# Gate tables from bf16 one-hots, with the gate split into three bf16 parts

### What does this kernel compute?

```python
cand_idx = i1[..., :, None] * PEER_NKEYS + i2[..., None, :]     # 128 x 128 experts
idx = take_along_axis(cand_idx, pos, axis=-1)
g = softmax(top, axis=-1)
n_sel = PEER_HEADS * PEER_TOPK                                   # 128 a token
act = gelu(einsum('tkd,td->tk', u_tab[ix], hx))
out = einsum('tk,tkd->td', gx * act, v_tab[ix])
```

### What does the change do?

The indices and the gate are turned into bf16 ahead of the loop. The gate is split into gate1, gate2 and gate3, bf16 each, whose sum is the float32 gate; gate1 is kept in float32 form as well, for ScalarE's scaling. Four bf16 tables of a group are made: the one-hot of the first index, and the one-hot of the second index times each of the three parts. VectorE makes the second and third part by multiplication from the plain one-hot, then ScalarE multiplies the plain one-hot by gate1 in place. The tables lie with the token innermost, so an operand of a product is read at every eighth element. Each token takes three accumulating products in place of one.

```diff
+        selb, gate1, numbers = sb("selb", [P, 2, TE], BF16), sb("gate1", [P, TE], BF16), sb("numbers", [P, P, G], BF16)
+        gate2, gate3 = (sel3[:, 0].bitcast(BF16)[:, i * TE:(i + 1) * TE] for i in range(2))
...
-        one, two = ([g.hT[:, 2 * i + s, 0:G * P].rearrange("p (g c) -> p g c", c=P) for s in range(R)] for i in range(2))
+        tables = [g.hT[:, i, 0:D].bitcast(BF16).rearrange("p (b c t) -> p b c t", b=2, t=G) for i in range(2 * R)]
+        one, first_part, second_part, third_part = ([tables[2 * s + i // 2][:, i % 2] for s in range(R)] for i in range(4))
...
-                act.wait_ge(hot_ready, r * 2 + 1)
+                act.wait_ge(low_ready, r * 2 + 2)
                 for q in range(G):
-                    z = act.activation(one[s][:, q], one[s][:, q], ACT.Identity, scale=sel3[:, 2, r * G + q:r * G + q + 1])
+                    z = act.activation(first_part[s][:, :, q], first_part[s][:, :, q], ACT.Identity, scale=sel3[:, 2, r * G + q:r * G + q + 1])
                 z.then_inc(pair_ready, 1)
+            act.wait_ge(parts_ready, 1)
...
-            numbers = iota[:].unsqueeze(1).broadcast_to([P, G, P])
+            link(dve.tensor_copy(selb[:], sel3[:, 0:2]))
+            link(dve.tensor_copy(gate1[:], sel3[:, 2]))
+            link(dve.tensor_tensor(sel3[:, 1], sel3[:, 2], gate1[:], ALU.subtract))
+            dve.tensor_copy(numbers[:], iota[:].unsqueeze(2).broadcast_to([P, P, G]))
+            link(dve.tensor_copy(gate2, sel3[:, 1]))
+            link(dve.tensor_tensor(sel3[:, 1], sel3[:, 1], gate2, ALU.subtract))
+            dve.tensor_copy(sel3[:, 2], gate1[:])
+            link(dve.tensor_copy(gate3, sel3[:, 1]))
+            dve.sem_inc(parts_ready, 1)
...
-                for i, hot in enumerate((one[s], two[s])):
-                    z = dve.tensor_tensor(hot, numbers, sel3[:, i, r * G:(r + 1) * G].unsqueeze(2).broadcast_to([P, G, P]), ALU.is_equal)
-                    z.then_inc(hot_ready, 1)
+                of_tokens = lambda x: x[:, r * G:(r + 1) * G].unsqueeze(1).broadcast_to([P, P, G])
+                dve.tensor_tensor(first_part[s], numbers[:], of_tokens(selb[:, 1]), ALU.is_equal).then_inc(two_ready, 1)
+                dve.tensor_tensor(one[s], numbers[:], of_tokens(selb[:, 0]), ALU.is_equal).then_inc(one_ready, 1)
+                dve.wait_ge(two_ready, r + 1)
+                for gates, part in ((gate2, second_part[s]), (gate3, third_part[s])):
+                    dve.tensor_tensor(part, first_part[s], of_tokens(gates), ALU.mult).then_inc(low_ready, 1)
...
-                pe.wait_ge(hot_ready, r * 2 + 2)
+                pe.wait_ge(one_ready, r + 1)
+                pe.wait_ge(low_ready, r * 2 + 2)
                 pe.wait_ge(pair_ready, r + 1)
...
-                        mm = pe.matmul(g.ps[2 * (q % 2) + b][:, c * P:(c + 1) * P], one[q % R][:, b * (G // 2) + c], two[q % R][:, b * (G // 2) + c],
-                                       start=True, stop=True)
+                        t = b * (G // 2) + c
+                        for i, part in enumerate((first_part, second_part, third_part)):
+                            mm = pe.matmul(g.ps[2 * (q % 2) + b][:, c * P:(c + 1) * P], one[q % R][:, :, t], part[q % R][:, :, t],
+                                           start=(i == 0), stop=(i == 2))
```

More of the change, by code:

```diff
@@ L1492, in hidden_and_gates @@
         top_ready, exp_done, sel_ready, turned, sel_copied = sem("top"), sem("exp"), sem("sel"), sem("turned"), sem("selc")
-        hot_ready, pair_ready, prod, copied, g_stored = sem("hot"), sem("pair"), sem("prod"), sem("copied"), psem("gst")
+        one_ready, two_ready, low_ready, pair_ready, prod, copied, g_stored = (
+            sem("one"), sem("two"), sem("low"), sem("pair"), sem("prod"), sem("copied"), psem("gst"))
+        parts_ready = sem("parts")
         picked, row_loaded, dots_done, gelu_done, added = sem("picked"), g.hg_rows, sem("dots"), sem("gelu"), sem("added")
@@ L1663, in dots, with lookup_tables @@
                 return n + many
-            def tables():
+            def lookup_tables():
                 dve.tensor_copy(steps.rearrange("p a k h -> p a (k h)"), row_col[:, 0:TOPK].unsqueeze(2).broadcast_to([P, TOPK, P]))
@@ L1724, in _ @@
             dve.wait_ge(small, 32)
-            tables()
+            lookup_tables()
             n = 0
```

### What does the profiler show before the change?

The page is one execution under the profiler, slowest core; times in us unless marked ns, Lnnn a source line. Parts: engine busy times, 40 slices in busy tenths (PEclk is TensorE's granted clock), DMA queues, the critical chain, the costliest instruction groups (busy, mean ns, idle before and its releaser), DMA issues. The chain is left out here.

```text
span 3441.5 us, 50444 instructions
## 1 busy us (share of the span) xinstructions
PE 3295.5 (96%) x17918; PEld 2976.1 (86%) x17918; DVE 2673.5 (78%) x4929; ACT 1265.5 (37%) x2326; POOL 1288.7 (37%) x922
## 2 busy tenths in 40 slices
PE   6989989797999999999999999998999999999998
PEld 4989989554999999999999999998888888888886
DVE  4565247695577788886888888884999999999997
ACT  4322235243322222223777777772222222222222
POOL 0001022110211244442855555533565556565550
PEclk9999999898999999999999999999999999999999
DMA  5245335552111587875999999978899999999994
GB/s 220 90 142 179 119 115 161 177 135 83 37 38 39 190 268 268 273 258 198 377 359 344 348 344 348 349 291 324 321 378 360 364 379 359 366 371 364 368 364 167
DMA packets 377151, 880.30 MB, mean 256 GB/s; under 512 B 31824, under 2 KB 200288, under 8 KB 372800
## 3 DMA queue, kind: packets, MB, share of 16 engines
q0 software_dynamic: 119920, 439.04, 34.8%
q1 hardware_dynamic: 251024, 379.51, 32.6%
q10 hardware_dynamic: 6080, 60.30, 4.4%
HBM read 740.55 MB, written 138.18 MB: 255 GB/s over the span
## 5 line engine op out<-in xcount | busy, mean ns | idle before, releaser
L1962 POOL DMA_INDIRECT hT<-peer_v,hT x372 | 545.6, 1467 | 438.7 <-DVE hrow L1983 332.5
L1791 PE MATMUL ps<-h_hi,u_hi 128*128 128x384 f32 x2048 | 693.4, 339 | 9.1 <-PEq L96 7.7
L1791 PE MATMUL ps<-h_lo,u_hi 128*128 128x384 f32 x2048 | 685.0, 334 | 0.0
L1791 PE MATMUL ps<-h_hi,u_lo 128*128 128x384 f32 x2048 | 684.8, 334 | 0.0
L2118 PE MATMUL ps<-v_hi,a_hi 128*128 128x512 f32 x1536 | 599.8, 390 | 14.1 <-DVE ga_rest L2000 11.6
L2118 PE MATMUL ps<-vw_rest,a_hi 128*128 128x512 f32 x1536 | 599.2, 390 | 0.0
L2118 PE MATMUL ps<-v_hi,ga_rest 128*128 128x512 f32 x1536 | 599.0, 390 | 0.0
L1983 DVE SCALAR_TENSOR_TENSOR hrow<-hT,dots,hrow 128x1024 f32<-128x1024 f32 x372 | 457.2, 1284 | 0.0
L1632 POOL DMA_INDIRECT hT<-u_rows,hT x212 | 313.3, 1478 | 374.7 <-DVE dots L1657 268.4
L1791 PEld LDWEIGHTS ps<-h_hi,u_hi 128*128 128x128 f32 x2048 | 385.3, 188 | 10.6 <-issue 10.6
L1791 PEld LDWEIGHTS ps<-h_lo,u_hi 128*128 128x128 f32 x2048 | 385.4, 188 | 0.0
(11 more groups left out here) (374 smaller groups left out, 5642.9 us busy)
## 6 DMA issues: line engine op xcount, KB each, us to landing
uw<-u_T SPq DMA_DIRECT2D x128, 512.0 KB, 5.3
vw<-peer_v SPq DMA_DIRECT2D x128, 512.0 KB, 8.2
s_d<-so SPq DMA_DIRECT2D x256, 192.0 KB, 5.6
gates_d<-big ACTq DMA_DIRECT2D x24, 2048.0 KB, 10.1
gt<-gates_d SPq DMA_DIRECT2D x32, 1536.0 KB, 28.6
ga<-s_d SPq DMA_DIRECT2D x128, 384.0 KB, 9.8
wmr<-w_modT POOLq DMA_DIRECT2D x32, 512.0 KB, 4.1
tok_d<-st SPq DMA_DIRECT2D x54, 216.0 KB, 2.1
```

Of the source, the lines that this page charges most:

```text
L1791: mm = pe.matmul(g.ps[4 + 2 * s + b][:, 0:HALF], u[s][:, k, :], h[:, k, b * HALF:(b + 1) * HALF], start=(k == 0 and i == 0), stop=(k == KD ...
L1962: pool.indirect_dma_start(rows[n % NU], None, g.v_rows, bass.IndirectOffsetOnAxis(ap=g.pick[m % GT][:, m // GT:m // GT + 1], axis=0)).then ...
```

### What were the times without the change?

| what | before |
| --- | --- |
| median of three runs | 3449.42 us |
| span of the profiled execution | 3441.5 us |
| TensorE busy in the span | 3295.5 us (96%) |
| VectorE busy | 2673.5 us (78%) |
| ScalarE busy | 1265.5 us (37%) |
| L1757, one-hot comparisons, 192 | 226.5 us, 1221 ns each |
| L1596, gates multiplied in, 768 | 232.8 us, 391 ns each |
| L1549, gelu of 384 contiguous elements, 256 | 124.9 us, 488 ns each |
| L1582, evacuation of four tokens' tables, 192 | 199.9 us, 1154 ns each |
| first and last start of the products, L1806 | 1627.0 and 2326.0 us |

### What did the forecast say?

The prediction took TensorE to bound the stage where the change acts: 3449 us before, plus 87 for the products and 10 for the startup, made about 3547 us, range 3440 to 3780.

### Did it help?

Run time went up by 15.3%.

The changed kernel takes 3978.4 us (median of four runs, 3956.47 to 3981.84) against 3448.8 us before: ratio 1.1528, 95% interval 1.1512 to 1.1544. That is 530 us slower. The profiled execution has a span of 3974.2 us.

A forecast was written before the change was run, and what follows sets the result against it.

The forecast's parts named there:

- Slower: Whole kernel: the change was expected to lengthen the time, with chance 0.79; faster had 0.15, within 0.2% had 0.06.
- TensorE bounds the stage: Between 1800 and 2100 us: TensorE is busy 300.00 of 300 us, so its gain or loss is the kernel's.
- VectorE's four bf16 passes: Group tables: four passes of about 0.69 us replace two of 1.22, adding 32 us over 96 groups, held by slack.
- The preparation ahead of the first group: Startup: TensorE waits 8.5 us for some 7,200 elements and 1.5 us more until the first table, 10 us.
- ScalarE's eight scalings: Table scaling on ScalarE: the eight scalings are kept, with no added time in the sum.
- the price of a product: TensorE's products: loading 128 stationary columns sets 0.109 us each; three take 0.326 us a token against 0.2125, adding 87 us.
- The upper end: TensorE's products: if strided loads slowed like ScalarE's strided evacuation, some 0.64 us a product and about 3780 us in all.
- The rival on the other side: TensorE's products: half-time bf16 loads and free stride give 0.164 us for three, saving 37 against 10, about 3421 us; faster 0.15.
- the row on strided access: Profile row for ScalarE's strided evacuation: 1154 ns for 512 elements, about twice the rate of its contiguous copies.

### Why was the prediction wrong?

The prediction was 3547 us with a range of 3440 to 3780; the time is 3978.4. Slower was right, the size was not.

**What was right.** TensorE bounds the stage (busy 300.00 of 300 us before and after), so its loss is the kernel's. VectorE's four bf16 passes for two float32 ones take 685 to 692 ns each, and its slack held them: even where the products are read from neighbouring elements and the stage is short again, VectorE is busy 269.26 of 300 us and TensorE 300.00. The preparation ahead of the first group was priced at 10 us and the startup took 9.9 longer, but that match is partly luck. VectorE's new conversions took 6.0 us and not the 8.5 forecast. ScalarE's eight scalings, which the prediction left at their old price, made up for it: they took longer on every eighth element. With them on neighbouring elements TensorE waits 13.36 us for the first product, and with the stride 15.79.

**The step that failed: the price of a product.** The prediction took the load of 128 stationary columns as the limit at 0.109 us, from float32 matmuls, and put three at 0.326 us a token, 87 us in all. The load isn't the limit: with both operands read from neighbouring elements a bf16 matmul with its load takes 0.055 us. The float32 pitch doesn't carry over to bf16; whether it is the load that sets it in float32 no run tested. What the prediction left out of its main sum is what cost the time, the read of the **moving** operand (the one that streams past the loaded, stationary one) at every eighth bf16 element, 16 bytes apart. In the changed kernel a matmul takes 0.227 us, a group of 24 takes 5.44 us against 1.70 us for the float32 products, and 96 groups lose 359 us. That this is the moving read is shown by changing the picked elements alone, in kernels that write the same tables to the same places (so their products pair other elements than the reference's, and they serve for timing only). With only the load from neighbouring elements the pitch is 0.219 us and the kernel takes 3947.38 us; with only the moving operand from neighbouring elements it is 0.063 us and 3503.56 us (one run each); with both, and ScalarE's scaling too, 0.055 us and 3416.11 us, 0.9916 of the kernel before.

**The missing term: the clock.** No term of the sum allowed for it. In or right behind 95 of the 96 groups of slow products the granted clock falls from 1.00 to 0.50, although the profile shows TensorE busy without a gap. The slow products don't care (0.234 us from start to start at either clock), but the fp32r matmuls behind them do: 0.32 us against 0.17 until the clock returns, some 4 us later in the passage shown. That is the remaining 161 us of the loss. It is a consequence of the same stride: with the load and ScalarE on neighbouring elements and the moving operand at every fourth, every second or each element the clock in the stage is 1.00, and with the load alone mended it is still 0.82. The Trainium skill ("TensorE: Matmul & The Clock Gate", section "What's actually happening") names two levels, 1.2 and 2.4 GHz; the trace agrees, with 0.50 and 1.00 in such stretches. Why the chip lowers the clock for a TensorE that is busy but slow is not shown.

**The upper end.** The prediction put it at 3780 us, from strided loads at about half rate, 0.64 us a token. The products came out at 3 x 0.227 = 0.68 us, so the pitch lay just past that tail, though by another operand. With that pitch and the startup alone the time would be 3449 + 359 + 10 = 3818 us, already out of the range; the clock put it 161 us further. The rival on the other side, 0.164 us a token and 3421 us where stride costs nothing, is what the kernel with neighbouring elements shows: 1.33 / 8 = 0.166 us and 3416.11 us. That rival got its number by halving the float32 pitch for a load in half the time; that the load takes half, or sets this pitch, is not shown. The idea of the change is worth about 28 us here in timing (3444.45 to 3416.11); the layout of its tables costs 562 us (3416.11 to 3978.4). What it would cost VectorE to write the right tables with a token's elements side by side was not measured.

**What the row on strided access was worth.** ScalarE's evacuation of the tables, at 1154 ns for 512 strided elements, warned of it, and it was put in the tail instead of the sum. With the step at four bytes a matmul took 0.057 us, at eight bytes 0.112, at sixteen 0.219: above a floor of 0.055 us the cost goes by the bytes spanned. The stride slowed ScalarE too, from 391 to 1065 ns for a scaling: hidden behind TensorE here, it cost 78 us once the products alone were read from neighbouring elements (3493.67 against 3416.11 us). The Trainium skill ("SBUF — State Buffer", section "Door 1: The DMA port swizzle") tells of 16-byte lines and says that "each access that crosses to a new line pays a penalty"; the time per 16 bytes, 1.71 ns at steps of eight and 1.75 at four, agrees. It also counts two hits on a line as enough for full rate; here two elements in 16 bytes took twice the floor and four ran at about the floor, and for TensorE's moving operand the measurement decides.

### What carries over to other kernels?

Price a matmul by how its moving operand lies, not only by its columns: a layout made for the engine that writes the tables (token innermost; VectorE's bf16 passes took 692 ns, the float32 ones before 1221) may make TensorE read one element from each 16 bytes, and here that was four times the pitch. Look for the rate in a row of the same type and the same step; when there is none, put the strided rate into the sum and not into the tail. When a stream on TensorE becomes slow by the way its operand is read, allow for the clock of what follows it: the loss was 359 us in the products and 161 us in matmuls that hadn't changed.

### What did the runs show of the hardware that was not expected?

- A moving bf16 operand of 128 columns costs 0.055, 0.057, 0.112 and 0.219 us at steps of 1, 2, 4 and 8 elements. At a step of 8 the time from start to start is the same at a granted clock of 1.00 and 0.50 (0.234 us with both operands strided); from neighbouring elements it is 0.056 us at 1.00 and 0.107 at 0.50.
- A stationary bf16 operand with a step of 8 elements costs little: 0.063 against 0.055 us a matmul with the moving operand contiguous, 0.227 against 0.219 with it strided.
- The granted clock falls to 0.50 while the profile lists TensorE as busy throughout (300.00 of 300 us busy at a mean of 0.81); a busy share of 100% doesn't show that the clock holds.
- ScalarE in place on 128 bf16 elements with a step of 8 took 5.01 us for eight, 0.63 us each, against 2.45 us for eight from neighbouring elements. Hidden behind TensorE it cost 2.4 us, in the startup (TensorE's wait of 15.79 us against 13.36); with TensorE quick it was the limit and cost 78 us.
